# Inverse denominators of a recurrent layer spread by a trip through memory instead of by matmuls, and head norms one head later

## The diff under test

The spreading of the inverse denominators of heads 0 to 2 takes another way: one transpose turns the eight columns into rows, ScalarE copies them out of PSUM, a DMA writes them to memory and another reads them back spread over all partitions, into the place of the head's two maxima, which are no longer needed. VectorE then multiplies the copied sums by these. The last head keeps its matmuls. The norm of head h - 1, until now in the loop of head h, ends in that of head h + 1 where there is one, and the places of its parts in the orders of TensorE, ScalarE, VectorE and GpSimd change. Three orders of VectorE's work change: of the reciprocals of the last output gates in this stage, of one block of weights in the Fourier stage (`cd`), and of the low parts of one unit of weights in the fast products of the feed-forward layers (`low_unit`). `made`, `high` and `low` are helpers that issue an instruction and raise its signal.

```diff
@@ -253,6 +253,8 @@
...
         away = nc.dram_tensor("away", (16, 128, S), F32, kind="Internal").ap()
+        inverse_out, inverse_in = (signal(n, 16) for n in ("io", "ii"))
+        inverse_rows = nc.dram_tensor("inverse_rows", (8, 128), F32, kind="Internal").ap()
         x_in = [signal(f"x{t}", 16) for t in range(DT // 2)]
@@ -381,6 +383,11 @@
...
             return Z[:, 4 + 2 * (h % 2) + d, :]
+
+        INVERSES = CDL[0:8, 0:3, :].rearrange("p a b -> p (a b)")[:, 0:128]
+
+        def both_maxima(h):
+            return Z[:, 4 + 2 * (h % 2):6 + 2 * (h % 2), :].rearrange("p a b -> p (a b)")
 
@@ -1461,7 +1468,7 @@
...
                 elif h > 1:
-                    pe.wait_ge(dv, "nrm", h - 2, d)
+                    pe.wait_ge(ev, "cp", h - 2, d)
                 return sums_of(h, d)
@@ -1520,7 +1527,7 @@
...
                         sums_bank(h, 1)
-                        pe.wait_ge(ev, "den", h - 1)
+                        pe.wait_ge(ev, "inv", h - 1)
                 for d in directions:
@@ -1536,11 +1543,14 @@
...
                 pe.wait_ge(ev, "den", h)
-                stat_free()
                 for t in range(4):
-                    inst = e.transpose(STAT[:, 2 * t:2 * t + 2], DR[:, t * 128:t * 128 + 128], IDN[0:2, 0:2])
+                    inst = e.transpose(DEN[:, 2 * t:2 * t + 2], DR[:, t * 128:t * 128 + 128], IDN[0:2, 0:2])
                 done(inst, ("dt", h))
-                stat["free"] = (dv, ("dmax", h))
+
+            def inverse_rows_of(h):
+
+                pe.wait_ge(dv, "dinv", h)
+                done(e.transpose(DEN[0:8, 128:256], DV[:, :], IDN[:, :]), ("nb", h, 1))
 
@@ -1608,7 +1618,7 @@
...
                         if nn < 2:
-                            pe.wait_ge(dv, "nrm", NH - 2, nn)
+                            pe.wait_ge(ev, "cp", NH - 2, nn)
                         elif nn < 4:
@@ -1631,8 +1641,7 @@
...
                     scores(h, 1)
-                    normalize(h - 1, 0)
-                    normalize(h - 1, 1)
+                    inverse_rows_of(h - 1)
                 scores(h, 2)
@@ -1645,21 +1654,19 @@
...
                 sums(h, 1, 0)
-                if h:
-                    head_sums(h - 1)
                 sums(h, 1, 1)
...
                 sums(h, 2, 0, 1)
+                if h:
+                    head_sums(h - 1)
                 if more:
...
                 sums(h, 3, 0)
-                if h:
-                    rms_last(("hn", h - 1), S, dv, "hn1", h - 1)
                 sums(h, 3, 1)
@@ -1670,9 +1677,12 @@
...
                     beside_sums(5)
+                    rms_last(("hn", h - 1), S, dv, "hn1", h - 1)
                 sums(h, 5, 0, 1)
...
                     scores(h + 1, 0)
+                    if h:
+                        rms_last(("hn", h - 1), S, dv, "hn1", h - 1)
                 else:
@@ -2505,8 +2515,7 @@
...
                 else:
-                    act.wait_ge(ev, "e", h - 2, 5, d)
-                    act.wait_ge(dv, "masked", h - 2, d)
+                    act.wait_ge(dv, "nrm", h - 2, d)
                 s = max_in[2 * (h % 2) + d]
@@ -2580,6 +2589,22 @@
...
                 sn.hand(i, lo, "pm", i)
+
+            def inverses_away(h):
+                act.wait_ge(mm, "nb", h, 1)
+                e.activation(INVERSES, DEN[0:8, 128:256], ACT.Copy).then_inc(ev.sem, ev.up(("inv", h)))
+                if h:
+                    act.wait_ge(inverse_in, "nb", h - 1)
+                act.wait_ge(ev, "inv", h)
+                e.dma_start(inverse_rows, INVERSES).then_inc(inverse_out.sem, inverse_out.up(("nb", h)))
+
+            def inverses_back(h):
+                act.wait_ge(inverse_out, "nb", h)
+                for d in range(2):
+                    act.wait_ge(ev, "e", h, 5, d)
+                    act.wait_ge(dv, "masked", h, d)
+                e.dma_start(both_maxima(h), inverse_rows.rearrange("a b -> (a b)").unsqueeze(0).to_broadcast([128, 2 * S])).then_inc(
+                    inverse_in.sem, inverse_in.up(("nb", h)))
 
@@ -2631,11 +2656,19 @@
...
                     weigh(h, 0, 0)
+                    inverses_away(h - 1)
                     exponents(h, 1, 1)
...
                 exponents(h, 2, 0)
+                if h > 1:
+                    head_norm(h - 2)
                 weigh(h, 1, 0)
+                if h:
+                    inverses_back(h - 1)
                 exponents(h, 2, 1)
+                if h > 1:
+                    sums_out(h - 1, 0)
+                    sums_out(h - 1, 1)
                 if h == 0:
@@ -2644,8 +2677,6 @@
...
                 exponents(h, 3, 0)
-                if h:
-                    head_squares(h - 1)
                 exponents(h, 3, 1)
@@ -2657,6 +2688,8 @@
...
                     weights(("po", 3), ahead=h)
+                if h:
+                    head_squares(h - 1)
                 weigh(h, 3, 0)
@@ -2677,13 +2710,14 @@
...
                     exponents(h + 1, 0, 0)
-                if h:
+                if not more:
                     head_norm(h - 1)
...
                     exponents(h + 1, 0, 1)
-                sums_out(h, 0)
-                sums_out(h, 1)
+                if h in (0, NH - 1):
+                    sums_out(h, 0)
+                    sums_out(h, 1)
 
@@ -3132,6 +3166,8 @@
...
                         fold(j + 2)
+                    if j == 6:
+                        weights(("cd", l, 7))
                     dft_add(j)
@@ -3513,11 +3549,15 @@
...
                         second_block(n)
+                    sooner = r % 2 == 0 and m == 5
+                    if sooner:
+                        low_unit(r, 11)
                     for q in SUMS_AT.get(p, ()):
...
                     if m + 6 < len(order):
-                        low_unit(r, m + 6)
+                        if not sooner:
+                            low_unit(r, m + 6)
                     elif m == whole - 5:
@@ -3753,14 +3793,18 @@
...
                 for d in range(2):
-                    made(e.tensor_tensor(DV[:, 4 * d:4 * d + 4], STAT[:, d:8:2], GC[:, 6:10, 32 * d + h], ALU.max), "dmax", h)
+                    made(e.tensor_tensor(DV[:, 4 * d:4 * d + 4], DEN[:, d:8:2], GC[:, 6:10, 32 * d + h], ALU.max), "dmax", h)
                 dve.wait_ge(dv, "dmax", h)
...
                 T = SN("dn", h, d)
-                dve.wait_ge(mm, "nb", h, d)
-                made(e.tensor_tensor(T, sums_of(h, d)[:, :], T, ALU.mult), "nrm", h, d)
+                if h + 1 < NH:
+                    dve.wait_ge(inverse_in, "nb", h)
+                    dve.wait_ge(ev, "cp", h, d)
+                else:
+                    dve.wait_ge(mm, "nb", h, d)
+                made(e.tensor_tensor(T, maximum(h, d) if h + 1 < NH else sums_of(h, d)[:, :], T, ALU.mult), "nrm", h, d)
 
@@ -3826,42 +3870,47 @@
...
                     weigh(h, 0, 1)
+                if h > 1:
+                    head_norm(h - 2)
+                    head_low(h - 2)
                 if h:
...
                     weigh(h, 1, 1)
-                    normalize(h - 1, 0)
-                    normalize(h - 1, 1)
-                    both_directions(h - 1)
                 else:
...
                 weigh(h, 2, 1)
+                if h:
+                    normalize(h - 1, 0)
+                    normalize(h - 1, 1)
+                    both_directions(h - 1)
                 weigh(h, 3, 0)
...
                     weights(("po", 3), ahead=h)
-                if h:
-                    rms_first(("hn", h - 1), S)
                 if 0 < h < NH - 1:
...
                 weigh(h, 4, 1)
+                if not more:
+                    rms_first(("hn", h - 1), S)
                 weigh(h, 5, 0)
                 weigh(h, 5, 1)
-                if h:
+                if h and more:
+                    rms_first(("hn", h - 1), S)
+                    last_gate(2 * h - 1)
+                if not more:
                     head_norm(h - 1)
...
                     masked(h + 1, 1)
-                if h:
+                if not more:
                     head_low(h - 1)
-                if 0 < h < NH - 1:
-                    last_gate(2 * h - 1)
                 denominators(h)
@@ -4201,7 +4250,7 @@
...
                     weighed_low(h, c)
-                    if c == 3 and h:
+                    if h and c == (5 if h + 1 < NH else 4):
                         root(("hn", h - 1), S)
```

## The program it belongs to

```python
def mlstm_chunkwise(q, k, v, i_pre, f_pre):
    ...
    s = jnp.einsum('bhctk,bhcsk->bhcts', q, k) * jnp.exp(dmat - m_t[..., None])
    w_inter = jnp.exp(inter - m_t)
    num = w_inter[..., None] * jnp.einsum('bhctk,bhckv->bhctv', q, c_in) + jnp.einsum('bhcts,bhcsv->bhctv', s, v)
    den = w_inter * jnp.einsum('bhctk,bhck->bhct', q, n_in) + jnp.sum(s, axis=-1)
    h = num / jnp.maximum(jnp.abs(den), jnp.exp(-m_t))[..., None]
    return h.reshape(bsz, nh, t_len, dk)

def mlstm_bidir(...):
    ...
    h_lat = h_f[:, :, lc:] + rev(h_b[:, :, lc:])

def mlstm_out(h, o, g):
    bsz, _, n, _ = h.shape
    h = h.transpose(0, 2, 1, 3)
    h = h * lax.rsqrt(jnp.mean(h * h, axis=-1, keepdims=True) + EPS) * g.reshape(M_HEADS, M_HD).astype(jnp.float32)
    return (h.reshape(bsz, n, M_W) * jax.nn.sigmoid(o.astype(jnp.float32))).astype(o.dtype)
```

## Where the time went without the edit

| | |
|---|---|
| time, median of 3 runs | 2897.54 us (2897.42 to 2897.93) |
| the profiled execution: its time, its span | 2899.34 us, 2897.5 us |
| busy: PE, DVE, ACT, POOL | 2887.8, 2019.4, 1253.4, 260.3 us |
| granted TensorE clock, mean | 0.999 |
| chain that ended last | PE 96%, DVE 2%, ACT 1% |

### Its profile

One profiled execution on the slowest core, in us unless ns is written; L12 is line 12 of the kernel. 1 busy time (PEld: TensorE's weight loads), 2 busy tenths in 40 slices (PEclk: granted clock), 3 DMA queues, 4 the chain that ended last, 5 costly groups with the idle time before them and its releaser, 6 DMA issues.

```text
span 2897.5 us, 39867 instructions
## 1 busy us (share of the span) xinstructions
PE 2887.8 (100%) x15999; PEld 2518.1 (87%) x15999; DVE 2019.4 (70%) x3139; ACT 1253.4 (43%) x2043; POOL 260.3 (9%) x211
## 2 busy tenths in 40 slices
PE   9999999999999999999999999999999999999999
PEld 8988888888888888888888889899989887899998
DVE  7967656865768776767866746765847668486684
ACT  4533333432535333323433435454635457455462
POOL 0300100000001200100000002100003006210001
PEclk9999999999999999999999999999999999999999
DMA  8554456344443433344544445432345331223222
GB/s 305 174 169 149 152 167 195 125 145 138 147 144 109 154 123 108 123 138 135 159 135 141 143 150 178 138 110 88 110 160 181 126 119 64 73 66 111 99 98 80
DMA packets 113960, 393.37 MB, mean 136 GB/s; under 512 B 12648, under 2 KB 16232, under 8 KB 113776
## 3 DMA queue, kind: packets, MB, share of 16 engines
q1 hardware_dynamic: 88704, 303.31, 31.2%
q10 hardware_dynamic: 25072, 87.52, 9.3%
HBM read 384.47 MB, written 6.31 MB: 135 GB/s over the span
## 4 chain that ended last, share of the span: by engine, by line
PE 96%; DVE 2%; ACT 1%; issue 0%; DMA 0%; POOL 0%; DVEq 0%; ACTq 0%
PE ps L653 30%; PE ps L654 29%; PE ps L655 29%; PE ps L868 1%; PE ps L883 1%; PE ps L782 1%; PE ps L869 1%; PE ps L719 0%; PE ps L720 0%; PE ps L723 0%; PE ps L756 0%; DVE GL L2872 0%; PE ps L747 0%; PE ps L1531 0%; PE ps L1532 0%
## 5 line engine op out<-in xcount | busy, mean ns | idle before, releaser
L653 PE MATMUL ps<-HH,WH 128*128 128x512 f32 (+1 forms) x2152 | 779.9, 362 | 0.1
L654 PE MATMUL ps<-HL,WH 128*128 128x512 f32 (+1 forms) x2152 | 776.3, 361 | 0.0
L655 PE MATMUL ps<-HH,WL 128*128 128x512 f32 (+1 forms) x2152 | 776.0, 361 | 0.0
L2830 DVE TENSOR_TENSOR WL<-stage,WH 128x1024 fp32r<-128x1024 f32 x424 | 531.0, 1254 | 339.9 <-ACT WH L1870 339.4
L653 PE MATMUL ps<-GH,WH 128*128 128x256 f32 (+2 forms) x2110 | 697.9, 331 | 1.2 <-ACT TAB L2317 1.2
L654 PE MATMUL ps<-GL,WH 128*128 128x256 f32 (+2 forms) x2110 | 696.1, 330 | 0.0
L655 PE MATMUL ps<-GH,WL 128*128 128x256 f32 (+2 forms) x2110 | 696.0, 330 | 0.0
L1870 ACT ACTIVATE WH<-stage 128x1024 fp32r<-128x1024 f32 x427 | 448.1, 1052 | 281.3 <-PE ps L655 272.3
L655 PEld LDWEIGHTS ps<-HH,WL 128*128 128x128 f32 x2152 | 407.0, 189 | 61.4
L653 PEld LDWEIGHTS ps<-HH,WH 128*128 128x128 f32 x2152 | 407.2, 189 | 59.6 <-issue 1.1
L654 PEld LDWEIGHTS ps<-HL,WH 128*128 128x128 f32 x2152 | 407.2, 189 | 57.7
(11 more groups left out here) (383 smaller groups left out, 3414.6 us busy)
## 6 DMA issues: line engine op xcount, KB each, us to landing
stage<-ws SPq DMA_DIRECT2D x533, 512.0 KB, 3.4
MST<-wm ACTq DMA_DIRECT2D x154, 512.0 KB, 3.4
Z<-wm SPq DMA_DIRECT2D x10, 512.0 KB, 9.3
TAB<-consts ACTq DMA_DIRECT2D x7, 448.0 KB, 3.6
MST<-wm SPq DMA_DIRECT2D x6, 512.0 KB, 8.9
away<-X SPq DMA_DIRECT2D x8, 256.0 KB, 4.5
X<-away SPq DMA_DIRECT2D x8, 256.0 KB, 3.8
Z<-max_rows ACTq DMA_DIRECT2D x8, 256.0 KB, 4.3
```

Of the source, the lines that this page charges most:

```text
L653: e.matmul(o, wh, mh, start=start, stop=False, **more)
L654: e.matmul(o, wh, ml, start=False, stop=False, **more)
L655: return e.matmul(o, wl, mh, start=False, stop=stop, **more)
L2830: e.tensor_tensor(wl, src, wh.bitcast(F32), ALU.subtract).then_inc(wlo.sem, wlo.up(("w", i)))
```

## On the chip

About level: a run takes 0.4% more time than it did.

| | before | after |
|---|---|---|
| time, median of 6 runs each | 2897.90 us (2897.42 to 2899.02) | 2909.13 us (2908.65 to 2912.16) |
| ratio | | 1.004 (1.0029 to 1.005) |
| the profiled execution: its time, its span | 2899.34, 2897.5 us | 2912.16, 2910.1 us |
| busy: PE, DVE | 2887.8, 2019.4 us | 2889.4, 2021.6 us |
| granted clock | 0.999 | 0.997 |

The kernel is 11.2 us slower. The profiled execution is 3.0 us above the median and shows more of a lowered clock than the timed ones (0.998 and 0.999), so its losses are read a little large.

What follows compares the result with a forecast made beforehand. The prediction took TensorE to bound the kernel everywhere the change acts. It summed 2.1 us from the turns and 1.7 us from orders elsewhere to 3.8 us off 2897.54, so 2893.8 us, range 2889.5 to 2898.5.

Steps and rivals of the forecast that it cites:

- TensorE bounds the stage: At three turns between heads, TensorE sheds 6.4 us of small matmuls; some 4.1 us stay after transposes and a first-turn wait.
- VectorE's new waiting: VectorE's products wait for the broadcast and the older norm stands ahead of weights; half of 4.1 us lost, 2.0 us.
- the other side: The strongest way to a slower kernel, TensorE waiting for the third chunk's weights: about 2899 us; no separate chance given.
- The prediction's own rival: VectorE stands behind the broadcast some 3 us beyond its slack in two heads: about 2899 us; no separate chance given.
- the orders elsewhere: New orders elsewhere remove TensorE's waits for VectorE's low weights, 1.4 us in one place, together perhaps 1.7 us.

## Review

### Why the prediction was wrong

The change made the kernel 11.2 us slower (2909.1 against 2897.9 us), where 3.8 us of gain were predicted (2897.54 less 3.8 is 2893.7, not 2893.8, which changes nothing). The main cause: VectorE works through its queue in order, and the change put two blocks ahead of weighings that TensorE waits for, the products with the inverses, for which a DMA must land, and the norm of the head two before, for which ScalarE must make a high part. With both waits taken out and both blocks cut to 8 columns with an operand in PSUM, so that GpSimd does not hold them up, and nothing moved, the kernel took 2899.7 us: 9.4 of the 11.2 us came back.

**That TensorE bounds the stage, so matmuls taken off it count.** This step failed first. The prediction took 6.4 us as TensorE's time at three turns, gave back the first turn's 1.65 us as a wait for GpSimd, and kept the other two as gain. With the spreading taken out of the kernel before, and nothing added, it took 2899.1 us against 2898.1: no gain. In the profiled executions the three turns took 12.60 us instead of 13.06, so 0.5 us, where the prediction counted on 4.1 after paying for the transposes. A busy TensorE is not a bounding one when the work that follows waits for a chain elsewhere. Here the chain runs from ScalarE's exponents over VectorE's weighing and ScalarE's high part to GpSimd's low part, and the spreading filled the time. The trace of before showed this at the second turn as at the first (GpSimd's first low part of four, and the sums that need it):

```profile
2436.20 5.50 POOL L4075 TENSOR_TENSOR GL<-SCR,GH 128x512 fp32r<-128x512 f32 x4 [5.69 <-ACT GH L1890]
...
2437.55 0.49 PE L653 MATMUL ps<-GH 128*128 128x512 f32 x1
```

2436.20 + 5.50 / 4 = 2437.58 us is within 0.03 us of the moment at which those sums began. The prediction made this sum at one turn and not at the other two. In the changed kernel ScalarE's copies of the sums went out of the second and third of these turns, and these got 0.85 us shorter each (3.64 instead of 4.49 and 4.50 us); the first, which kept its copies, stayed (4.14, 4.07). In the second turn ScalarE's first high part started 1.50 us after the transposes instead of 2.43, so the copies are the likely reason; no run moved them alone. 1.6 us is the gain that the change had at its turns.

**That VectorE's new waiting costs half of what TensorE saves, 2.0 us.** The mechanism was named and its size was missed by far. Between the turns the three heads took 17.0 us longer in the profiled execution (73.39 instead of 56.39 us). No single part explains it. Without the trip the kernel took 2907.0 us, 2.1 less than the 2909.1; with the norms back in the next head's loop 2906.7, 2.4 less; with VectorE's new work on 8 columns 2903.2, 5.9 less; with no standing and no width 2899.7. In the profiled execution the two blocks made TensorE stand 1.80 us twice (behind the products) and 2.09 us twice (behind the norm). The parts of the size:

- The products got slower by the move. They multiplied a bank of PSUM with a tile in SBUF, 683 ns each beside GpSimd or not; now both operands lie in SBUF. The rows of VectorE's groups (busy us, mean ns of one, idle before; for the sum of the two directions least/median/most ns), before:

```profile
L3763 DVE TENSOR_TENSOR SCR<-ps,SCR 128x512 f32<-128x512 f32 x8 | 5.2, 683 | 0.4 <-PE ps L1556 0.4
...
L3769 DVE TENSOR_TENSOR SCR<-SCR x4: 693/1789/1814, 2418.0 to 2488.1; 128x512 f32<-128x512 f32 x4
```

and after:

```profile
L3807 DVE TENSOR_TENSOR SCR<-Z,SCR 128x512 f32<-128x512 f32 x6 | 8.3, 1428 | 2.6 <-DMA Z<-inverse_rows 2.6
...
L3813 DVE TENSOR_TENSOR SCR<-SCR x4: 692/756/767, 2421.8 to 2501.9; 128x512 f32<-128x512 f32 x4
```

- The sum behind the products got faster by the same move, 756 instead of 1789 ns, so that products and sum together took 3.2 us in each head before and 3.5 to 3.8 us after. The block grew little; what changed is what stands behind it: the third chunk's weighing before, the fourth's after.
- The wait for the landing is the 2.6 us at the end of the products' line, 0.6 to 1.1 us in each head.
- The older head's norm holds VectorE for 0.97 us at ScalarE's high part beside its own 0.74 + 1.29 + 0.86 us, in two heads; TensorE stood 2.09 us each time.
- At the end of the fourth head, the third head's norm ends where TensorE already needs it: 1.33 us.

That half of the gain would be lost to the slack was a guess and came from no row. The slack could have been read from the trace of before: the time between a weighing's end and the start of the scores that need its bank. In the third head these are the second chunk's weighing (the end of the first line) and the fourth chunk's scores, then the fourth chunk's weighing and the sixth chunk's scores:

```profile
2434.82 2.64 DVE L3748 TENSOR_TENSOR SCR<-ps,SCR 128x512 f32<-128x512 f32 x4
...
2438.80 0.39 PE L653 MATMUL ps<-GH 128*128 128x512 f32 x1
...
2442.35 0.89 DVE L3748 TENSOR_TENSOR SCR<-ps,SCR 128x384 f32<-128x384 f32 x2 [1.01 <-ACT SCR L2562]
...
2444.56 0.40 PE L653 MATMUL ps<-GH 128*128 128x512 f32 x1
```

That is 1.34 and 1.32 us of slack. The norm put 3.81 us ahead of the first (2437.15 to 2440.96 us after the change); an estimate from the two is a wait of 2.5 us, and 2.09 were measured.

**That the other side ends at about 2899 us.** The prediction's own rival, VectorE standing behind the broadcast, named one of the two blocks; it gave it 3 us in two heads, with neither the slower products nor the older norm, nor what follows a standing TensorE: in the profiled execution the granted clock fell to its lower level after several of these waits (0.93, 0.88 and 0.95 on average in the three heads, 6.7 us worth). That is a consequence and not the cause. The kernel with each head's norm back in the next head's loop kept a whole clock through the stage and was still 8.7 us slower than before. How much the clock takes in the changed kernel's other executions is open, since their mean clock was 0.998 to 0.999 and only one execution's rows show the stage.

**That the orders elsewhere give 1.7 us.** Alone they gave 0.8 us, ratio 0.9998 (0.9988 to 1.0007): not clear of noise, and the wait of 1.4 us for VectorE's low weights, on which the term rested, is also missing from the trace of the kernel before without the spreading, which has none of the new orders. A single wait of one execution was taken for a steady one. It was also a weight load's wait: the matmul at the same place stood 1.22 us, and for ScalarE, which ended after VectorE's low part:

```profile
2599.91 0.35 PE L653 MATMUL ps<-GH,WH 128*128 128x256 f32 x1 [1.22 <-ACT TAB L2317]
```

The gain of this term is not shown.

Moving each of the two blocks one weighing later, with ScalarE's and TensorE's parts of them, did not help: 2920.8 us, since the products then held up the fifth chunk's weighing, and TensorE's sums waited for its low part (3.7 us once). Whether some other place has room was not tried.

### What to carry to other kernels

Before pricing work taken off a busy engine, look at what the next instruction on that engine waits for: if another engine's result lands at the same moment, the work was filling a wait, and a kernel without it, leaving everything else, shows so in one run. When work moves to a queue in order, count what the engine will stand for at that place (a DMA, another engine's answer) and set it against the time at which the next item of that queue is needed. A short operation that meets another engine can cost more than a long one that meets none: here 8 columns took up to 1.33 us beside GpSimd, and 512 columns with an operand in PSUM 0.68 us.

### What the runs showed of the hardware that was not expected

A VectorE product with both operands in SBUF can be held up by GpSimd even when it is small. With the products with the inverses cut to 8 columns and both operands in SBUF (VectorE's lines by tile; ns as least/median/most):

```profile
L3808 DVE TENSOR_TENSOR SCR<-Z,SCR x6: 154/502/1333, 2419.9 to 2466.6; 128x8 f32<-128x8 f32 x6
```

With one of the operands in PSUM, the same 8 columns at the same places in the queue (groups by form; busy us, mean ns):

```profile
L3795 DVE TENSOR_TENSOR SCR<-ps,SCR 128x8 f32<-128x8 f32 x6 | 0.7, 155 | 0.0
```

154 ns when free, up to 1333 ns beside GpSimd's 1.28 us operations, and 155 ns on average with PSUM on one side. The Trainium skill, "SBUF — State Buffer", section "SBUF: two separate sides", describes this as a lock: a VectorE operation with two SBUF inputs and a GpSimd operation that reads SBUF exclude each other for the whole instruction, and whoever starts first blocks the other. The trace agrees for the case where GpSimd starts first: in the third head of the kernel with 8 columns, a product of the older head's norm took 1.28 us; it began 0.02 us after a GpSimd operation of 1.28 us (2435.71) and ended 0.02 us after it.

TensorE's granted clock fell to 0.50 after a wait of 1.75 us in the kernel before without the spreading, while after one of 1.79 us in the changed kernel with each head's norm back in the next head's loop it did not. In the kernel with 8 columns it fell at the first of two waits of 1.56 us and not at the second. The runs do not show what decides.
